# Recurrence chunks: turned inverse for odd heads, shared row products, alternating state and level steps, spread weight splits

**Profile.** One profiled execution on the slowest core, in us unless ns is written; L12 is line 12 of the kernel. 1 busy time (PEld: TensorE's weight loads), 2 busy tenths in 40 slices (PEclk: granted clock), 3 DMA queues, 4 the chain that ended last, 5 costly groups with the idle time before them and its releaser, 6 DMA issues.

```text
span 745.3 us, 25766 instructions; the slowest of 8 cores (733.8 to 745.3 us)
## 1 busy us (share of the span) xinstructions
PE 669.9 (90%) x10394; PEld 580.6 (78%) x10394; DVE 502.5 (67%) x802; ACT 408.2 (55%) x774; POOL 172.4 (23%) x187
## 2 busy tenths in 40 slices
PE   4979989989999987978967999999999886899998
PEld 3868867767777776867866999999999874677886
DVE  4683858667565757454352788887666785689996
ACT  5565535444534544340331677775555565698874
POOL 0120014344333033223040142220000723022100
PEclk9998999999999999798875899999999986999999
DMA  8621201210112111012034357677777691589991
GB/s 249 216 84 57 87 30 50 85 62 5 33 59 73 48 61 59 32 33 88 32 119 152 114 199 255 226 218 238 224 229 229 228 357 63 195 262 326 346 331 66
DMA packets 32532, 108.45 MB, mean 146 GB/s; under 512 B 3456, under 2 KB 5760, under 8 KB 32416
## 3 DMA queue, kind: packets, MB, share of 16 engines
q1 hardware_dynamic: 32352, 106.71, 43.8%
q0 software_dynamic: 64, 0.10, 0.0%
HBM read 106.17 MB, written 0.52 MB: 143 GB/s over the span
## 4 chain that ended last, share of the span: by engine, by line
PE 79%; DVE 8%; issue 6%; ACT 3%; DMA 3%; DVEq 0%; POOL 0%; ACTq 0%; SPq 0%; POOLq 0%
PE ps L432 15%; PE ps L2037 13%; PE ps L672 7%; PE ps L434 6%; PE ps L977 6%; PE ps L470 5%; PE ps L669 5%; DMA w_raw<-weights 3%; PE ps L1040 2%; PE ps L1011 2%; DVE w_lo L405 2%; PE ps L1003 2%; PE ps L448 2%; PE ps L1032 1%; PE ps L849 1%
## 5 line engine op out<-in xcount | busy, mean ns | idle before, releaser
L405 DVE TENSOR_TENSOR w_lo<-w_raw,w_hi 128x1024 fp32r<-128x1024 f32 x172 | 214.2, 1257 | 55.9 <-ACT w_hi L400 52.4
L400 ACT CAST w_hi<-w_raw 128x1024 fp32r<-128x1024 f32 x172 | 179.9, 1048 | 70.0 <-PE ps L434 23.1
L432 PE MATMUL ps<-h,w_hi 128*128 128x384 f32 (+1 forms) x296 | 84.9, 364 | 0.0
L432 PE MATMUL ps<-hidden,w_hi 128*128 128x384 f32 x256 | 74.3, 364 | 0.0
L434 PE MATMUL ps<-h,w_lo 128*128 128x192 f32 (+1 forms) x296 | 73.2, 247 | 0.0
L672 PE MATMUL ps<-own_x,w_own 128*128 128x196 f32 x272 | 62.8, 363 | 2.2 <-issue 1.8
L434 PE MATMUL ps<-hidden,w_lo 128*128 128x192 f32 x256 | 64.4, 252 | 0.0
L1220 ACT COPY diag_y<-ps 128x256 f32<-128x256 f32 x32 | 12.0, 376 | 87.0 <-PE ps L977 86.8
L470 PE MATMUL ps<-h_first_half,w_hi 128*128 128x512 f32 x144 | 49.2, 426 | 11.3 <-DVE h_first_half L510 10.3
L434 PEld LDWEIGHTS ps<-h,w_lo 128*128 128x128 f32 x296 | 57.6, 195 | 0.0
L432 PEld LDWEIGHTS ps<-h,w_hi 128*128 128x128 f32 x296 | 56.6, 191 | 0.1
(11 more groups left out here) (305 smaller groups left out, 1453.7 us busy)
## 6 DMA issues: line engine op xcount, KB each, us to landing
w_raw<-weights SPq DMA_DIRECT2D x172, 512.0 KB, 4.9
w_own<-weights SPq DMA_DIRECT2D x17, 512.0 KB, 3.7
x_first_half<-xw SPq DMA_DIRECT2D x4, 512.0 KB, 8.3
x_second_half<-xw SPq DMA_DIRECT2D x4, 512.0 KB, 12.8
own_x<-xw SPq DMA_DIRECT2D x2, 392.0 KB, 5.3
residual<-xw SPq DMA_DIRECT2D x1, 768.0 KB, 10.2
constants<-consts SPq DMA_DIRECT2D x1, 704.0 KB, 12.0
lora_w<-lora SPq DMA_DIRECT2D x1, 512.0 KB, 10.7
```

The source lines that it names most:

```text
L400: nc.scalar.copy(WH[slot][:, :], WR[raw][:, :]).then_inc(w_hi, 1)
L405: nc.vector.tensor_tensor(WL[slot][:, :], WR[raw][:, :], WH[slot][:, :].bitcast(F32), ALU.subtract).then_inc(w_lo, 1)
L432: nc.tensor.matmul(pair, WH[slot][:, w], both(k), start=first and k == 0, stop=False, skip_group_check=True)
```

**Starting point.**

| | before |
|---|---|
| median of 3 runs | 748.25 us (747.76 to 749.7) |
| profiled execution: its own time, span of the slowest core | 746.85 us, 745.3 us |
| spans of the 8 cores | 733.8 to 745.3 us |
| TensorE, VectorE, ScalarE, GpSimd busy | 90%, 67%, 55%, 23% of the span |
| chain that ended last | PE 79%, DVE 8%, issue 6%, ACT 3%, DMA 3% |
| 150 to 185 us (about one body) | PE 32.30 us busy of 35, granted clock 0.95 |
| 375 to 403 us (last chunk, start of the output projection) | PE 19.04 us busy of 28, granted clock 0.63 |

**Reference program.**

```python
def step(state, inp):                       # rwkv7_scan, in each head
    r_t, w_t, k_t, v_t, a_t, b_t = inp
    sa = jnp.einsum("bhvk,bhk->bhv", state, a_t)
    state = (state * w_t[:, :, None, :] + sa[..., None] * b_t[:, :, None, :]
             + v_t[..., None] * k_t[:, :, None, :])
    return state, jnp.einsum("bhvk,bhk->bhv", state, r_t)
kk = kk / jnp.maximum(jnp.linalg.norm(kk, axis=-1, keepdims=True), 1e-12)   # a = -kk, b = kk * rate
out = (group_norm(out) + bonus(r, k, v)) * g                                # then @ w_out, residual, MLP
```

**Modification.**

- Key norms: TensorE makes them once by token (4 matmuls, not 16); VectorE builds the copy with the halves exchanged from them.
- Odd heads have the halves of their rows exchanged all through the inverse, and the unknowns, z and their scaling by the norms are each one instruction on 128 partitions.
- The products with A and with R share one instruction of double width in the last two chunks; n stands in banks 4 and 5 and comes later in the body.
- On TensorE the state's steps and the level steps alternate in a new order; dense pieces are fewer and larger (the sums are the same).
- On VectorE the start of the next inverse comes ahead of the bonus product, and the next keys ahead of m1; the last chunk's four weight splits stand between its steps, not ahead of it.

```diff
     return u + 1 if u < FIRST["own"] else u + 1 - N_OWN
-STEPS_PRE = (1, 1, 2, 1, 1, 2, 1, 1, 1, 1, 1, 2, 1)
-THREE_UNITS = (2, 2, 2, 2, 2, 3, 3, 2, 1, 1, 1, 1, 2)
-FOUR_UNITS = (3, 2, 3, 0, 3, 2, 3, 3, 2, 3, 0, 4, 4)
-STEPS_OWN = {0: (0, 2, 2, 1, 1, 2, 1, 1, 1, 1, 1, 2, 1), 3: FOUR_UNITS, 4: THREE_UNITS, 5: THREE_UNITS, 6: THREE_UNITS, 7: FOUR_UNITS}
+STEPS_PRE = (1, 1, 2, 1, 1, 2, 1, 2, 1, 1, 1, 2, 0)
+THREE_UNITS = (1, 1, 2, 4, 2, 3, 3, 3, 0, 1, 1, 3, 0)
+FOUR_UNITS = (1, 3, 4, 4, 4, 4, 4, 3, 0, 1, 1, 3, 0)
+STEPS_OWN = {0: (0, 2, 2, 1, 1, 2, 1, 2, 1, 1, 1, 2, 0), 3: FOUR_UNITS, 4: THREE_UNITS, 5: THREE_UNITS, 6: THREE_UNITS, 7: FOUR_UNITS}
 DENSE_BODIES = NT
 LAST_BODY_OWN = 4
...
-                for part in two:
-                    rows = half_rows(part)
-                    nc.tensor.matmul(PS[rows, B_PREP, 2 * p:2 * p + 2], T6[:, p, rows], blk[:, 0:P:RH],
-                                     start=True, stop=True)
-            for p in range(4):
-                for part in two:
-                    m = nc.tensor.matmul(PS[half_rows(1 - part), B_PREP, 8 + 2 * p:10 + 2 * p], T6[:, p, half_rows(part)],
-                                         blk[:, 0:P:RH], start=True, stop=True)
+                m = nc.tensor.matmul(PS[:, B_PREP, 2 * p:2 * p + 2], T6[:, p], blk[:, 0:P:RH], start=True, stop=True)
             prep_pe.done(m, e, "n2")
         def low_rank_banks(e):
-            return B_PREP, B_H if e else B_Z[1]
+            return B_PREP, B_H if e else B_N[1]
...
-            prep_dve.done(nc.vector.tensor_scalar(now, PS[:, B_PREP, 0:16], 1e-24, None, ALU.max), e, "max")
+            nc.vector.tensor_scalar(now[:, 0:8:2], PS[:, B_PREP, 0:8:2], 1e-24, None, ALU.max)
+            for part in two:
+                m = nc.vector.tensor_scalar(now[half_rows(1 - part), 1:8:2], PS[half_rows(part), B_PREP, 1:8:2], 1e-24, None,
+                                            ALU.max)
+            prep_dve.done(m, e, "max")
             prep_dve.wait(dve, e, "max")
             prep_dve.done(nc.vector.reciprocal(now, now), e, "rn")
...
         def start_inverse_pe(m, pairs):
             for p in pairs:
                 for q in range(4):
                     for par in two:
                         rows, cols = half_rows(par), quarter(q)
-                        last = nc.tensor.matmul(block_bank((B_L, B_H)[par], 32)[cols, p], ARBK[rows, m % 2, B_, p, cols],
+                        last = nc.tensor.matmul(block_bank(diag_banks(m)[par], 32)[quarter(q ^ 2 * par), p], ARBK[rows, m % 2, B_, p, cols],
                                                 ARBK[rows, m % 2, A_, p, cols], start=True, stop=True)
...
                     lev_dve.wait(t, n, f"tt{k - 1}")
                 lev_pe.done(diag_products(8, TTC, YLC), n, f"dt{k}")
-            def row_products(name, left, right):
-
-                first = ROW_AT[name]
+            def row_products(name, left, banks):
+
+                right = slice(A_, R_ + 1 if n >= LATE else A_ + 1)
+                w = RH * (2 if n >= LATE else 1)
                 for p in range(4):
                     for part in two:
                         for par in two:
                             rows, cols = half_rows(par), half_rows(part)
-                            out_rows = cols if name == "m" else turned(par, part)
-                            m = MM(PS[out_rows, B_M[par], first + RH * p:first + RH * p + RH], ARBK[rows, s, left, p, cols],
-                                   ARBK[rows, s, right, p, cols], start=True, stop=True)
+                            m = MM(PS[turned(par, part), banks[par], w * p:w * p + w].rearrange("p (a m) -> p a m", m=RH),
+                                   ARBK[rows, s, left, p, cols], ARBK[rows, s, right, p, cols], start=True, stop=True)
                 inv_pe.done(m, n, name)
...
                 inv_pe.done(m, n, name)
             def z_of_state(chunk_n, part):
-                for p in range(4):
-                    for par in two:
-                        m = MM(PS[half_rows(part), B_Z[par], RH * p:RH * p + RH],
-                               ARBK[half_rows(par), chunk_n % 2, A_, p, half_rows(part)], SP_[half_rows(par), p],
-                               start=part == 0 and p == 0, stop=part == 1, skip_group_check=True)
+                for h in range(8):
+                    m = MM(PS[turned(h, part), B_Z, head(h)], ARBK[half_rows(h % 2), chunk_n % 2, A_, h // 2, half_rows(part)],
+                           SP_[half_rows(h % 2), h // 2], start=part == 0 and h < 2, stop=part == 1, skip_group_check=True)
                 return m
             def value_sums():
                 for h in range(8):
                     for part in two:
-                        m = MM(PS[half_rows(part), B_Z[h % 2], RH * (h // 2):RH * (h // 2) + RH], NTM[turned(h, part), h],
-                               TOK[turned(h, part), 2, head(h)], start=part == 1 and h < 2, stop=part == 0,
+                        rows = turned(h, part)
+                        m = MM(PS[rows, B_Z, head(h)], NTRK[rows, h, 0], TOK[rows, 2, head(h)], start=False, stop=part == 0,
                                skip_group_check=True)
                 return m
             def unknowns(part):
                 for h in range(8):
-                    m = MM(PS[turned(h, part), B_M[0], head(h)], TIT[half_rows(part), h], ZZ[half_rows(part), h],
-                           start=True, stop=True)
+                    rows = turned(h, part)
+                    m = MM(PS[rows, B_M[0], head(h)], TIT[rows, h], ZZ[rows, h], start=True, stop=True)
                 return m
...
             def out_unknowns(part):
                 for h in range(8):
                     rows = turned(h, part)
-                    m = MM(out_at(h, part), UU[rows, head(h)], RB[rows, h], start=False, stop=True,
+                    m = MM(out_at(h, part), UU[rows, head(h)], MTRB[rows, h, 1], start=False, stop=True,
                            skip_group_check=True)
                 return m
-            if inv:
-                level_y(0)
-            dense_pe(t, n, 0)
             if state:
                 inv_act.wait(t, c, "z")
                 inv_dve.wait(t, c, "tt4_1")
+                if inv:
+                    lev_dve.wait(t, n, "mtc")
                 st_pe.done(unknowns(0), c, "u0")
             if inv:
-                dense_pe(t, n, 1)
+                level_y(0)
+                dense_pe(t, n, 0)
             if prep:
                 low_rank_pe(t, e)
-            if inv:
-                level_dt(0)
             if state:
                 if outp:
                     if c > LATE:
                 if outp:
                     out_unknowns(0)
             if inv:
-                dense_pe(t, n, 2)
-                level_y(1)
+                dense_pe(t, n, 1)
+                level_dt(0)
             if state:
                 st_dve.wait(t, c, "half")
                 second_pe.done(z_of_state(c, 1), c, "z")
                 if outp:
                     out_state(1)
             if inv:
-                dense_pe(t, n, 3)
-                level_dt(1)
+                dense_pe(t, n, 2)
+                level_y(1)
             if state:
                 second_act.wait(t, c, "z")
                 st_pe.done(unknowns(1), c, "u1")
             if inv:
-                dense_pe(t, n, 4)
-                level_y(2)
+                dense_pe(t, n, 3)
+                level_dt(1)
             if state:
                 st_dve.wait(t, c, "u1")
                 if c < NT - 1:
                     out_values(1)
                     st_pe.done(out_unknowns(1), c, "o")
             if inv:
+                dense_pe(t, n, 4)
+                level_y(2)
                 dense_pe(t, n, 5)
                 level_dt(2)
-                if not state:
-                    t.wait_ge(evicted, IN_BODIES)
                 if state:
                     st_dve.wait(t, c, "add")
-                row_products("m", B_, A_)
-                row_products("n", K_, A_)
+                else:
+                    t.wait_ge(evicted, IN_BODIES)
+                row_products("m", B_, B_M)
             if outp:
                 st_act.wait(t, c, "o")
                 out_pe.done(MM(bank(B_OUT), blk, k_part(c), start=True, stop=True), c, "mean")
             if inv:
                 dense_pe(t, n, 6)
                 level_y(3)
-                if state:
-                    st_dve.wait(t, c, "next")
-                else:
-                    t.wait_ge(blocks_zero, 2)
-                z_of_state(n, 0)
                 if prep:
                     t.wait_ge(za_act, e + 1)
                 to_tokens("tok1")
+                row_products("n", K_, B_N)
                 dense_pe(t, n, 7)
-                if n >= LATE:
-                    inv_dve.wait(t, n, "n")
-                    row_products("rb", B_, R_)
-                    row_products("rk", K_, R_)
             if outp:
                 out_act.wait(t, c, "sq")
                 out_dve.wait(t, c, "d")
```

(151 more changed lines are left out.)

5 lines of the change are left out of this document (removed).

**Effect.** New time over old: 1.0104, so slower.

| | before | changed |
|---|---|---|
| median | 748.3 us | 755.61 us |
| ratio, 95% interval | | 1.0104 (1.0071 to 1.0137) |
| span of the slowest core in the profile | 745.3 us | 754.1 us |
| spans of the 8 cores | 733.8 to 745.3 us | 747.8 to 754.1 us |

The account below looks back on a forecast made before the run. The prediction took TensorE to bound the recurrence (97 to 397 us). It summed 748.25 - 8.5 - 5.5 - 2 + 11 - 3 = 740.25, so 740 us, range 733 to 748 us.

Parts of the forecast that it names:

- State wait, 11 us: Second z product behind dt0: TensorE waits for VectorE's level sum, transpose and state add, about 1.6 us in seven bodies, 11 us lost.
- Key norms, 5.5 us won: Key norms in each body: four matmuls should take 0.26 us where two groups of sixteen took 1.03; 5.5 us won.
- Late row products and the diagonal wait, 2 us won: Late row products in two bodies and the diagonal products' changed wait: about 2 us won together.
- The other waits of the alternation: Remaining waits where state and level steps alternate on TensorE: should about balance, so no time was counted for them.
- Last chunk, 5.5 us of wait and 3 us of clock: Last chunk: with spread splits TensorE starts 5.5 us earlier, and a kept-up clock gives perhaps 3 us more, 8.5 in all.
- Absorbed issue gaps, 3 us: TensorE's gaps named issue: may partly be absorbed in the new waits, counted as 3 us won.

**Why the prediction was wrong.**

The prediction said 740 us, faster by 1.1%; measured were 755.61 us, slower by 1.0%. The main cause of the slower time is a wait that the prediction had: TensorE's level product dt0 (the first dt product of a body's inverse) stands directly ahead of the second z product (of the decayed keys with the state), which needs the half-updated state, and VectorE does level sum and transpose ahead of the state add. It cost 11.4 us in seven bodies. With VectorE's add put ahead of the two, and nothing else changed, the kernel took 0.996 of the time before (0.9931 to 0.9989), where the change as made took 1.0104 (1.0071 to 1.0137). With the product moved in the same way in the kernel before, and nothing else, it took 1.0231 (1.0195 to 1.0268). What made the forecast wrong is what it set against that wait: the step that failed most is that the other waits of the new order would balance, which were put at nothing and came to about 7 us; then the gain from the key norms (5.5 us, measured 0.9), the value sums that it left out (3.6 us lost) and the last chunk (8.5 us, measured 5.3).

- **State wait, 11 us.** Right: 11.4 us, 1.6 us each. Its price in time is higher. Putting the add first shortened the stretch of the recurrence from 312.2 to 296.1 us in the traces, 11.1 us of it gaps and the other 5.0 us TensorE's own work, at a mean granted clock of 0.956 and not 0.950. The clock's part repeats in the timed runs: the mean clock was 0.948 in the five of the changed kernel and 0.957 in nine of the ten with the add first (on another chip). The timed runs show 1.4%, about 11 us, less than the traces, as they go by the slowest core: with the add first the cores lie further apart, 730.2 to 742.7 us and not 747.8 to 754.1.
- **Key norms, 5.5 us won.** Wrong, the term that was mis-sized most. The prediction took four matmuls to cost a quarter of sixteen, 0.26 us. They take 0.88 us from start to next start in the changed kernel, where the two groups of sixteen records took 1.03 us together. Over the recurrence that is 6.5 to 5.6 us, so 0.9 us won. Two records of one matmul with 128x64 weights took 0.06 us, with 128x128 weights 0.22 us: the count of instructions was the wrong unit. Whether the size of the weights or the two output halves in turn made the small ones cheaper wasn't parted. The group in the changed kernel, and the next one on TensorE:

```profile
203.60 0.95 PE L823 MATMUL ps<-constants,prep_t 128*128 128x2 f32 x8
204.48 0.68 PE L1026 MATMUL ps<-z_part,tri_inv_t 64*64 64x64 f32 x16
```

- **Late row products and the diagonal wait, 2 us won.** Mostly wrong. Half the instructions at double width take the same time: the row products of all chunks went from 12.2 to 12.5 us. The diagonal products' wait for VectorE, 1.3 us before, is gone; it is counted in the next item.
- **The other waits of the alternation "should about balance".** Wrong. The gaps at a step's start in bodies 0 to 7 rose from 8.5 to 27.0 us, by 18.5, of which the state wait is 11.4; the other 7.1 us the prediction put at nothing and gave no reason for it. The low-rank products waited for the inverse norms 7.0 us against 0.3 us, and dense pieces for the eviction of the unit before them 3.4 us against 0.8 us. At the start of body 2 VectorE still does the next inverse, an eviction, a weight split and the decay to the next chunk, and the norms only behind them:

```profile
166.95 1.96 DVE L403 TENSOR_TENSOR w_lo<-w_raw,w_hi 128x1024 fp32r<-128x1024 f32 x1
168.83 1.45 DVE L1430 TENSOR_TENSOR decay_to_next<-decay_ends 128x4 f32<-128x4 f32 x1
170.20 0.15 DVE L890 TENSOR_SCALAR key_norm_inverse_squares<-ps 128x4 f32<-128x4 f32 x1
170.36 0.33 DVE L892 TENSOR_SCALAR key_norm_inverse_squares<-ps 64x4 f32<-64x4 f32 x2
...
170.94 1.16 PE L836 MATMUL ps<-decay_aaa_in,lora_w 64*128 64x128 f32 x16 [2.21 <-DVE key_norm_inverse_squares L892]
```

  VectorE isn't later than before: from the start of TensorE's diagonal products to the end of VectorE's inverse norms it took 7.6 us here and 7.4 us before. TensorE is earlier: in its new order the low-rank products come one dense piece sooner. Putting the old sizes of the dense pieces back didn't help (ratio 1.019; the wait 7.9 us). Moving the norms ahead of the split, or the low-rank products back behind a dense piece, wasn't tried.
- **Value sums.** Left out of the prediction. Turning the odd heads put every input half and output half of this product on the same 64 partitions, two pairs of halves in place of four, and the same 32 records took 1.08 us and not 0.62: 5.2 to 8.8 us over eight bodies. With the outputs spread over four pairs again, and over the two banks of before (odd heads' sums left out of z), they took 5.05 us. The bank isn't what counts: the z product, with two pairs in both kernels, went from two banks to one and kept its 0.61 us for sixteen records. The Trainium skill, "TensorEngine Tiling (Array Packing)", section "Tiling Modes", has four independent tiles in 64x64 mode that can work in parallel; the table of its section "Tile-to-Partition Mapping" ties each to one pair of an input half and an output half. The traces agree: with two of the four pairs in use the group took 1.7 times as long.
- **Last chunk, 5.5 us of wait and 3 us of clock.** The 5.5 us of wait went and the clock's part mostly came, yet the sum is 3.2 us short of 8.5. From the last block product of the inverse to the first split of the mixer's output it took 21.7 us before and 16.4 us after, 5.3 us less. Gaps gave 2.9 of them (9.1 to 6.2 us), as a new gap named issue, 3.0 us on the slowest core, took back about half of the wait. TensorE's work gave the other 2.4 (12.6 to 10.2 us): groups of sixteen records took 0.66 us and not 1.12, until that gap, behind which they took 1.12 again. With the splits alone spread in the kernel before, that stretch took 14.8 us and the kernel 0.9905 of its time (0.9874 to 0.9936), about 7 us.
- **Absorbed issue gaps, 3 us.** Right in kind: gaps inside a group fell from 15.7 to 10.7 us, 5 us.

The sum: in the traces the stretch of the recurrence became 11.2 us longer. Gaps at a step's start gave +18.5, gaps inside groups -5.0, gaps in the last chunk -2.9, TensorE's work +0.6. That +0.6 is +3.6 for the value sums, +0.3 for the row products, -0.9 for the key norms and -2.4 for the last chunk. Against the 8.0 us that the prediction won, the misses are the other waits 7.1, key norms 4.6, value sums 3.6, last chunk 3.2, row products 2.3 and state wait 0.4, less 2.0 for the gaps inside groups: 19.2 us, from -8.0 to +11.2. The mean of the eight cores' spans rose by the same 11.2 us (739.3 to 750.5); the medians moved by 7.3 us and the slowest core's span by 8.8, because the cores lie closer together after the change. From the first split of the mixer to the end it took about 346 us on both sides.

**What to carry to other kernels.**

When products of two chains alternate on one engine, put the partner engine's steps in the same order: a step that needs B directly behind one that feeds A costs all of A and B if the partner does A first, here 1.6 us each time, and moving the one line of B ahead of A gave it back. Don't price fewer, larger matmuls by their number (four with 128x128 weights took nearly as long as sixteen with 128x64), and look at which pairs of partition halves a rearrangement leaves in use. Where one change has an independent part that takes away a long wait, time that part alone: here it was worth 0.95% by itself, where the whole change with the state wait taken away was worth 0.4% (the two intervals just overlap).

**What the runs showed of the hardware.**

- Waits came back a second time through the clock, in one comparison made both ways. With seven waits of 1.6 us added to the kernel before, more of the time was granted at the lower of TensorE's two levels (1.2 against 2.4 GHz): the mean of the eight cores was 0.935 and not 0.946 of full speed, and TensorE's own work in the recurrence took 6.0 us more, on top of 13 us of gaps. With the waits taken out of the changed kernel the mean went from 0.950 to 0.956 and the work fell by 5.0 us. It isn't so for every wait: the changed kernel has 10.6 us more gaps than the kernel before and was granted 0.950 against 0.946.
- Matmuls of two columns are not cheap with full weights: 0.11 us a record with 128x128 weights, 0.032 us with 128x64 weights in alternating halves (1.03 us for 32 records).
- Small matmuls of 64x64 took about twice as long over two pairs of an input half and an output half (1.08 us for 32 records, 0.61 us for 16) as over four (0.62 us for 32).
- VectorE's product of 128x4 elements (the decay to the next chunk) took 0.15 us or up to 1.45 us, and the difference goes with what GpSimd did beside it. Of 56 in the changed kernel's trace, eight took 0.15 us, beside a GpSimd copy of 128x1; the other 48 took 0.92 to 1.45 us, and each ended about 0.02 us after a GpSimd tensor_tensor of 128x512 to 128x784 elements that ran beside it. With the old sizes of the dense pieces 27 of them had no such instruction beside them, and all of these took 0.15 us. One pair in the changed kernel:

```profile
204.06 1.81 POOL L1446 TENSOR_TENSOR diag_x<-diag_mt,constants 128x768 f32<-128x768 f32 x1 [8.44 <-DVE diag_inv_t L959]
...
204.96 0.92 DVE L1430 TENSOR_TENSOR decay_to_next<-decay_ends 128x4 f32<-128x4 f32 x1
```

  The inverse norms, for which the low-rank products wait, stand directly behind this product. The kernel before has the same 1.45 us (at 164.24 us), so it isn't what the change cost.
